# Conv's shifted copies: written once to DRAM and read back on SyncE's queue, in place of 16 copies a chunk on ScalarE's

### Which function is being tuned?

```python
mod = (jax.nn.silu(c) @ w_ada + b_ada)[:, None, :]
sh1, sc1, g1, sh2, sc2, g2 = jnp.split(mod, 6, axis=-1)
h = (_rms(x) * (1.0 + sc1) + sh1).astype(dt)
a_val, a_gate, u, ga, gb = jnp.split(h @ w_in, ..., axis=-1)
a = a_val * jax.nn.sigmoid(a_gate)
a_ext = jnp.concatenate([conv_hist.astype(dt), a], axis=1)      # 30 rows of history
conv = depthwise_conv(a_ext, conv_w, width=31) + conv_b
o_a = jax.nn.silu(layer_norm(conv) * ln_g + ln_b) @ w_conv_out
pooled = trailing_means(pool_hist, u, windows=(2, 4, 8, 16)) - u
o_b = (mix(pooled) * pool_scale) @ w_pool_out
m = jax.nn.sigmoid(ga) * o_a + jax.nn.sigmoid(gb) * o_b
x = x + g1 * (m @ w_out)
h2 = _rms(x) * (1.0 + sc2) + sh2
x = x + g2 * (jnp.square(jax.nn.relu(h2 @ w_ff1)) @ w_ff2)
y = _rms(x) * final_g
```

### Which lines change?

Each chunk that TensorE convolves is written once, all 128 channels, to a DRAM scratch, and four reads of it, each into 32 partitions, fill the same tile with the four shifts; all five transfers go through SyncE. In tiles 1 to 3 TensorE's conv of chunks 6 and 7, and their eviction and sums, move from F1's outputs 3 to 7 to its outputs 9 to 13. GpSimd loads the first half of the sample's conv history in stage A, after the modulation blocks, and VectorE's copies that append the new sample columns to it move from stage A to the first sample conv of each half. SyncE loads the pooling matrices in stage A and not at the start. The order and place of layer norm are as before.

```diff
--- before.py
+++ after.py
@@ -58,7 +58,7 @@
 dve_lvar dve_ldiag1 dve_ldiag2 dve_ltn dve_slvar dve_sldiag dve_sln dve_merge
 pool_step pool_ident pool_mask pool_acc pool_wq pool_cacc pool_ctail pool_chain pool_spool pool_msum pool_ln
 in_c in_bT in_xs in_cw in_cwr in_vec in_psc in_pm in_u in_x0 in_x1 in_sh0 in_sh1 in_sh2 in_sh3
-rep0 rep1
+rep0 rep1 wr0 wr1
 ring0 ring1 ring2 ring3 ring4 scr0 scr1 scr2 scr3 scr4 save0 save1 save2 save3 save4
 out_y0 out_y1 out_ys out_ncs out_nps out_ncp out_npp out_old_c out_old_u
 """.split()
@@ -232,6 +232,7 @@
     ncs_new = dout("ncs_new", [128, NCH * NW])
     nps_new = dout("nps_new", [128, NCH * NW])
     wscr = nc.dram_tensor("wscr", [32, 128, 4096], BF16).ap()
+    cscr = nc.dram_tensor("cscr", [len(PE_CONV), 128, AW + 2], BF16).ap()
 
     with ExitStack() as st:
         def sb(name, shape, dt=F32):
@@ -437,7 +438,7 @@
                     q.wait_ge("act_cf", cf_count(t - 1, j if t == 1 else j - 4))
                 bank_at["conv", t, j] = b
                 q.wait_ge("pool_wq", u + 1)
-                q.wait_ge(f"rep{u % 2}", 256 * (u // 2 + 1))
+                q.wait_ge(f"rep{u % 2}", 64 * (u // 2 + 1))
                 a = (rep_t0 if t == 0 else rep_cf)[u % 2]
                 for g in range(8):
                     for c in range(4):
@@ -534,8 +535,8 @@
                         hook(j)
 
             def conv_slot(t, stage, i):
-                if 0 < t < NTILES and stage == "F1" and i in (3, 5):
-                    conv_pe(PE_CONV.index((t, 6 + i // 5)))
+                if 0 < t < NTILES and stage == "F1" and i in (9, 11):
+                    conv_pe(PE_CONV.index((t, 6 + i // 11)))
 
             def stage_U(t, hook):
                 if t == 0:
@@ -992,6 +993,12 @@
             def s_conv(u):
 
                 hf, tt = divmod(u, 4)
+                for b in (2 * hf, 2 * hf + 1):
+                    if tt == 0:
+                        q.wait_ge("dve_sa", b + 1)
+                        q.wait_ge(f"in_sh{b}", 16)
+                        dve.tensor_copy(out=aes[:, 2 * b:2 * b + 2, :, HC:HC + LS],
+                                        in_=a32[:, 2 * b * NW:(2 * b + 2) * NW].rearrange("p (c n t) -> p c n t", c=2, t=LS)).then_inc(s["dve_saes"], 1)
                 cc = slice(4 * hf, 4 * hf + 4)
                 o = sct.rearrange("p (c n k) -> p c n k", n=NS, k=HC)
                 q.wait_ge("in_cw", 16)
@@ -1062,10 +1069,6 @@
                         sp = psum[bank_at["smp", "A", b]]
                         o = a32[:, 2 * b * NW:(2 * b + 2) * NW]
                         dve.tensor_tensor(out=o, in0=sp[:, 0:128], in1=ts[:, 0:128], op=ALU.mult).then_inc(s["dve_sa"], 1)
-                        q.wait_ge("dve_sa", b + 1)
-                        q.wait_ge(f"in_sh{b}", 16)
-                        dve.tensor_copy(out=aes[:, 2 * b:2 * b + 2, :, HC:HC + LS],
-                                        in_=o.rearrange("p (c n t) -> p c n t", c=2, t=LS)).then_inc(s["dve_saes"], 1)
                     hook(j)
 
             def pool_turn(t, pos):
@@ -1346,22 +1349,6 @@
                 q.wait_ge("pe_snorm_sum", m)
                 act.activation(out=sts[0:NW, 0, 0:1], in_=psum[bank_at["ssum", m]][0:NW, 0:1], func=AF.Sqrt, bias=epst[0:NW, 0:1], scale=1.0).then_inc(s["act_ssd"], 1)
 
-            def conv_rep(u):
-
-                t, j = PE_CONV[u]
-                q.wait_ge("dve_const", 1)
-                q.wait_ge("dve_a", 8 * t + j + 1)
-                if u >= 2:
-                    q.wait_ge("pe_conv", u - 1)
-                if t == 0:
-                    q.wait_ge("pool_acc", 7)
-                else:
-                    q.wait_ge("dve_ltn", 8 * t)
-                a = (rep_t0 if t == 0 else rep_cf)[u % 2]
-                for r in range(4):
-                    for c in range(4):
-                        act.dma_start(out=a[32 * r:32 * r + 32, c, :], in_=aext[32 * c:32 * c + 32, j, r:r + AR]).then_inc(s[f"rep{u % 2}"], 16)
-
             def conv_out(t, j):
                 e = cf_count(t, j) - 1
                 i = e - 8 * t
@@ -1379,10 +1366,8 @@
             def conv_slot(t, stage, i):
                 if not 0 < t < NTILES:
                     return
-                if stage == "F1" and i in (0, 1):
-                    conv_rep(PE_CONV.index((t, 6 + i)))
-                if stage == "F1" and i in (4, 6):
-                    conv_out(t, 6 + i // 6)
+                if stage == "F1" and i in (10, 12):
+                    conv_out(t, 6 + i // 12)
                 if (stage, i) in EVICT:
                     p = EVICT[stage, i]
                     conv_out(t, 2 * p)
@@ -1522,10 +1507,7 @@
                 act.activation(out=h[:, j, :], in_=cf[:, j, :], func=AF.Identity, bias=mcol(SH1, j), scale=mcol(SC1, j)).then_inc(s["act_h"], 1)
 
             def hook_A0(j):
-                if j == 6:
-                    conv_rep(0)
                 if j == 7:
-                    conv_rep(1)
                     q.wait_ge("in_pm", 16)
                     q.wait_ge("in_psc", 16)
                     for g in range(4):
@@ -1535,13 +1517,10 @@
 
             def hook_U0(j):
                 if j in (2, 4, 6):
-                    conv_rep(j // 2 + 1)
                     conv_out(0, j // 2 - 1)
 
             def hook_G00(j):
                 if j % 2 == 0:
-                    if j < 6:
-                        conv_rep(5 + j // 2)
                     conv_out(0, 3 + j // 2)
 
             dsts = {m: PLAN.index(("merge", B_PO + m)) for m in range(2)}
@@ -1718,8 +1697,8 @@
             def conv_slot(t, stage, i):
                 if not 0 < t < NTILES:
                     return
-                if stage == "F1" and i in (5, 7):
-                    j = 6 + i // 7
+                if stage == "F1" and i in (11, 13):
+                    j = 6 + i // 13
                     weights_build(PE_CONV.index((t, j)) + 2)
                     conv_add(t, j)
                 if (stage, i) in EVICT:
@@ -1857,13 +1836,14 @@
             weights_build(0)
             weights_build(1)
             ada(SC1, 0)
-            load_sh(0)
             ada(SC1, 1)
             ada(SH1, 0)
-            load_sh(1)
             ada(SH1, 1)
 
             def hook_A0(j):
+                if j == 1:
+                    load_sh(0)
+                    load_sh(1)
                 if j == 3:
                     load_sh(2)
                     load_sh(3)
@@ -1999,6 +1979,27 @@
             def ada(v, half):
                 block(("ada", ADA0 + 2 * v + half))
 
+            def conv_write(u):
+
+                t, j = PE_CONV[u]
+                q.wait_ge("dve_const", 1)
+                q.wait_ge("dve_a", 8 * t + j + 1)
+                sp.dma_start(out=cscr[u], in_=aext[:, j, :]).then_inc(s[f"wr{u % 2}"], 16)
+
+            def conv_read(u):
+
+                t, j = PE_CONV[u]
+                q.wait_ge(f"wr{u % 2}", 16 * (u // 2 + 1))
+                if u >= 2:
+                    q.wait_ge("pe_conv", u - 1)
+                if t == 0:
+                    q.wait_ge("pool_acc", 7)
+                else:
+                    q.wait_ge("dve_ltn", 8 * t)
+                a = (rep_t0 if t == 0 else rep_cf)[u % 2]
+                for r in range(4):
+                    sp.dma_start(out=a[32 * r:32 * r + 32, :, :], in_=cscr[u][:, r:r + AR].rearrange("(q c) x -> c q x", c=32)).then_inc(s[f"rep{u % 2}"], 16)
+
             def load_x(t):
                 if t >= 2:
                     q.wait_ge(f"out_y{t % 2}", 64 * (t // 2))
@@ -2046,6 +2047,12 @@
             def stage_F(t):
                 for j in range(8):
                     block(("w", B_F1 + j))
+                    if t < LAST and j == 0:
+                        conv_write(PE_CONV.index((t + 1, 6)))
+                        conv_write(PE_CONV.index((t + 1, 7)))
+                    if t < LAST and j == 1:
+                        conv_read(PE_CONV.index((t + 1, 6)))
+                        conv_read(PE_CONV.index((t + 1, 7)))
                     if t == 0 and j in (2, 5):
                         ada(G2, j // 4)
                 for j in range(8):
@@ -2059,7 +2066,6 @@
             sp.dma_start(out=flat(cw[:]), in_=cw_in).then_inc(s["in_cw"], 16)
             sp.dma_start(out=flat(vecs[:]), in_=vec_in).then_inc(s["in_vec"], 16)
             sp.dma_start(out=psc[:], in_=psc_in).then_inc(s["in_psc"], 16)
-            sp.dma_start(out=pmF, in_=pmT_in).then_inc(s["in_pm"], 16)
             ada(SC1, 0)
             ada(SC1, 1)
             ada(SH1, 0)
@@ -2069,18 +2075,34 @@
                 if j == 3:
                     q.wait_ge("dve_a", 4)
                     sp.dma_start(out=uxs[:, 0:UTOT], in_=uhist).then_inc(s["in_u"], 16)
+                    conv_write(0)
+                    conv_write(1)
+                if j == 4:
+                    sp.dma_start(out=pmF, in_=pmT_in).then_inc(s["in_pm"], 16)
                 if j == 5:
+                    conv_read(0)
+                    conv_read(1)
+                    conv_write(2)
```

(9 more changed lines are left out.)

### What does the profiler show before the change?

How to read it: one execution, slowest core, us unless ns; L and a number is a source line. 1 busy time by engine, 2 the same in 40 slices (tenths; PEclk the granted TensorE clock), 3 DMA queues, 4 the chain that set the end, 5 groups by cost and what they waited for, 6 DMA issues and landing times.

```text
span 1316.4 us, 18677 instructions; the slowest of 8 cores (1297.4 to 1316.4 us)
## 1 busy us (share of the span) xinstructions
PE 1063.0 (81%) x6163; PEld 506.8 (39%) x6274; DVE 701.3 (53%) x1088; ACT 465.3 (35%) x800; POOL 433.0 (33%) x401
## 2 busy tenths in 40 slices
PE   2465446678969999797959999699489997979995
PEld 1232223334435555343424444344234443434442
DVE  1315147234684677944698288546972886540012
ACT  2112112232617603433526414336156133326500
POOL 4202456226302215636201237372001164430011
PEclk9987778799989999988989999799789998988998
DMA  9999664369966999765775977475857733432421
GB/s 183 179 190 186 121 144 76 75 192 160 206 148 131 180 180 214 234 124 190 198 162 130 185 182 232 163 229 152 185 151 187 227 139 130 160 128 96 160 97 64
DMA packets 51533, 212.91 MB, mean 162 GB/s; under 512 B 7616, under 2 KB 15296, under 8 KB 37440
## 3 DMA queue, kind: packets, MB, share of 16 engines
q0 software_dynamic: 20304, 76.68, 36.6%
q1 hardware_dynamic: 20384, 127.28, 28.1%
q10 hardware_dynamic: 10752, 7.76, 2.3%
HBM read 237.71 MB, written 45.34 MB: 215 GB/s over the span
## 4 chain that ended last, share of the span: by engine, by line
PE 57%; DMA 13%; ACTq 8%; POOL 7%; issue 7%; DVE 5%; ACT 3%; POOLq 0%; DVEq 0%; SPq 0%
PE ps L684 17%; PE ps L663 15%; ACTq L1363 8%; PE ps L640 4%; PE ps L571 3%; DMA ring<-wblk 3%; PE ps L619 3%; PE ps L518 3%; DMA xT<-shist 3%; PE ps L523 3%; POOL tp L1744 2%; DMA tqn<-aext 2%; PE ps L596 2%; DMA cf<-aext 2%; DVE ps L988 2%
## 5 line engine op out<-in xcount | busy, mean ns | idle before, releaser
L988 DVE SCALAR_TENSOR_TENSOR ps<-aext,cw_sb,ps 128x512 f32<-128x512 bf16 x540 | 362.3, 748 | 0.2 <-DVE xs L916 0.2
L663 PE MATMUL ps<-s_t,ring 128*128 128x512 bf16 x995 | 230.8, 384 | 8.2 <-ACT r2f L1499 3.6
L684 PE MATMUL ps<-r2f,ring 128*128 128x512 bf16 x1000 | 220.4, 379 | 1.3
L1682 POOL TENSOR_TENSOR accN<-accN,tqn 128x512 f32<-128x512 f32 x84 | 107.2, 1276 | 261.9 <-ACT tqn L1318 259.0
L1658 POOL DMA_DIRECT2D ring<-wblk x72 | 52.4, 729 | 332.0 <-PE ps L663 84.6
L571 PE MATMUL ps<-h,ring 128*128 128x512 bf16 x497 | 128.0, 415 | 27.1 <-DVE dgB L858 7.5
L663 PEld LDWEIGHTS ps<-s_t,ring 128*128 128x128 bf16 x1024 | 98.6, 99 | 129.2 <-issue 19.5
L684 PEld LDWEIGHTS ps<-r2f,ring 128*128 128x128 bf16 x1024 | 99.6, 98 | 118.9
L1145 DVE SCALAR_TENSOR_TENSOR xT<-ps,modT,xT 128x512 f32<-128x512 f32 x32 | 24.0, 751 | 196.4 <-PE ps L684 196.4
L1318 ACT ACTIVATE tqn<-xT 128x512 f32<-128x512 f32 x84 | 52.0, 626 | 212.3 <-DVE xT L1145 174.7
L1498 ACT ACTIVATE ps<-ps 128x512 f32<-128x512 f32 x128 | 74.7, 583 | 126.4 <-PE ps L663 64.2
(11 more groups left out here) (166 smaller groups left out, 1200.1 us busy)
## 6 DMA issues: line engine op xcount, KB each, us to landing
ring<-wblk POOLq DMA_DIRECT2D x72, 1024.0 KB, 14.9
ring<-wscr SPq DMA_DIRECT2D x68, 1024.0 KB, 5.6
wscr<-ring SPq DMA_DIRECT2D x32, 1024.0 KB, 10.0
xT<-xin SPq DMA_DIRECT2D x8, 1024.0 KB, 13.9
yo<-xT SPq DMA_DIRECT2D x12, 512.0 KB, 2.6
tqn<-aext ACTq DMA_DIRECT2D x128, 33.8 KB, 8.1
cf<-aext ACTq DMA_DIRECT2D x96, 33.8 KB, 6.4
yo<-xT SPq DMA_DIRECT2D x8, 256.0 KB, 2.1
```

Of the source, the lines that this page charges most:

```text
L663: m = pe.matmul(psum[b][:, 0:NT], lhsT=wcol(slot, k, jj), rhs=s_t[:, k, :], start=k == 0, stop=k == 7)
L684: m = pe.matmul(psum[b][:, 0:NT], lhsT=slot[:, k * 128:(k + 1) * 128], rhs=r2f[:, k * 512:(k + 1) * 512], start=k == 0, stop=k == 31)
L988: dve.scalar_tensor_tensor(out=psum[b][:, 0:NT], in0=aext[:, j, k:k + NT], scalar=cw[:, j, k:k + 1], in1=psum[b][:, 0:NT], op0=ALU.mult, o ...
L1682: pool.tensor_tensor(out=accN[:, :], in0=accN[:, :], in1=tq[i % 2][:, :], op=ALU.add).then_inc(s["pool_acc"], 1)
```

### What were the times without the change?

| | us |
|---|---|
| time before, median of 3 | 1339.46 (1317.24 to 1441.14) |
| the profiled execution, its own time | 1317.95 |
| its span, slowest core (of 1297.4 to 1316.4) | 1316.4 |
| PE busy | 1063.0 (81%) |
| VectorE (DVE) busy | 701.3 (53%) |
| ScalarE (ACT) busy | 465.3 (35%) |
| GpSimd (POOL) busy | 433.0 (33%) |
| DMA, mean share and rate | 0.67, 162 GB/s |
| granted TensorE clock, mean of the slowest core | 0.911 |

### What did the forecast say?

The prediction took TensorE's waits for ScalarE's queue of shifted-copy issues to bound the kernel around the change. F1 40, tile 0 32 and the front 8 us make 80 us of 1316, so about 1238 us, range 1200 to 1285.

### What happened to the run time?

Change in run time: -3.2%.

The kernel after takes 1276.18 us (median of 4 runs, 1272.57 to 1335.78) against 1328.35 us before; the ratio is 0.968 (95% interval 0.963 to 0.973), so it is 3.2% or about 42 us faster. The forecast was 1238 us, 1200 to 1285, and 80 us gained: the direction was right, the gain was about half. The profiled execution took 1272.57 us and has a span of 1271.0 us (1316.4 before), at a mean granted clock of 0.922 (0.911).

The account below looks back on a forecast made before the run.

Parts of the forecast that it names:

- ScalarE's queue bounds the kernel around the change: Around the change TensorE waits for ScalarE's queue: 224 copy issues hold 8% of the chain, about 105 us, their landings 53 us.
- tile 0 gives 32 us: Tile 0, 138 to 280 us: of 59 us of idle TensorE, 32 us come back; the DMA engines are half busy (0.54).
- the front gives 8 us: Stage A: the later load removes VectorE's 19 us wait for sample history; 8 us counted, since DMA was full there.
- F1 gives back 40 of 47 us: Start of F1 in tiles 1 to 3: TensorE idles 47 us together; conv six slots later gives back 40 us.
- VectorE can lose the stalls and not become the limit: F1: VectorE uses the stalls for taps (27.6 of 29 us busy), but idles 25 us later in the same F1.
- the clock should rise from 0.76: TensorE's clock, expected to rise from 0.76; nothing was counted for it in the gain.
- The other side, reads behind saves and late saves: SyncE's queue: each of 14 chunks waits about 10 us more, 140 us against 80 gained, near 1375 us; chance of slower 0.03.
- The sum: Whole kernel: F1 40, tile 0 32 and the front 8 us, together 80 us of 1316, so about 1238 us.

### Why the prediction got the direction right and the size wrong

**The main cause.** ScalarE's 224 issues, 8% of the chain or about 105 us, are gone, as forecast, and with them TensorE's wait for ScalarE's queue; of the 45.4 us that the slowest core's span fell, 17.6 came in tile 0 and 28.9 behind it, most of it in F1, where the conv now stands six outputs later. The gain is 3.2% (ratio 0.968) and not the forecast 6%. The largest part that is missing is tile 0's, 14.4 us: the DMA engines filled up there, and the landings took the place of the issues. From 144 to 175 us their share went from 0.60 to 0.94, and from 130 to 144 us from 0.49 to 1.00. TensorE's waits ahead of tile 0's convs only fell from 44.7 to 33.3 us. With the same issues and waits but small transfers in tile 0, the waits fell to 10.4 us, and the kernel took 0.951 of the time before, 22 us less than with full copies. So it is what the copies move, on engines that were by then full, that costs those 22 us, and not the number of issues and handshakes. How they divide between the added write and the four reads was not tried.

**Step: ScalarE's queue bounds the kernel around the change.** Right. It no longer stands in the chain (8% to 0%). But 105 us of the chain gave 45 us of span: waits for transfers (13% to 17%) and for GpSimd (7% to 10%) moved up into its place.

**Step: tile 0 gives 32 us, since TensorE idles 59 of 142 us there and the DMA engines are only half busy (0.54).** This is the step that failed: 17.6 us came, the difference between stage U's start (1.1 us later than before) and PO's (16.5 us sooner). The share of 0.54 was taken for room, but the engines were half busy because everything waited for ScalarE. The weight blocks and copies that had been spread by those waits came closer together: between 111 and 175 us the kernel after moved 226, 163 and 173 GB/s in turn, about 12 MB, and the one before 195, 104 and 116, about 9 MB. In tile 0 a 136 KB write took 20.1 us to land in the median and a 135 KB read another 14.3, against 8.1 us for a direct copy of 34 KB.

**Was it the order in SyncE's queue?** The strongest rival: the save stands behind the conv's transfers in one queue. The wait is real. A save of 1 MB took 32.9 us to land instead of 11.3, and GpSimd stood on it for 47.8 us. The Trainium skill, page DMA: Bandwidth & Descriptors, section Queues, rings and completion order, says that a DMA engine takes turns between the queues with work and consumes each in order; the traces agree: with the conv's transfers on ScalarE's queue the same save landed in 12.2 us. But the convs then waited 31.1 us, stages U and G together took 153.5 us as against 153.2, and the kernel was slower (0.989). The cleaner test is the kernel with that save moved to tile 1: GpSimd was free at 93.8 us, stage PO began 4.5 us sooner on the slowest core and 7 us sooner in the median of the cores, and the kernel took the same time (0.970). The third conv then waited 16.5 us for its reads where it had waited 13.2 for GpSimd's weights. So that save's place in the queue can explain some 5 to 7 of the 14.4 us that are missing in tile 0, and it cost the kernel no time that could be measured.

**Step: the front gives 8 us, because VectorE waited 19 us for the sample history.** Wrong. The wait went and stage A was done sooner, but stage U then waited for its weight block until 111.0 us, where before it started at 109.9. The engines were full from the start to 130 us in both (share 0.93 or more). With the loads back at their old places the kernel took 0.965 of the time before, not to be told from 0.968: the deferral was worth nothing. Two megabytes more in this stretch put stage U's start off by 11.2 us.

**Step: F1 gives back 40 of 47 us.** Right in kind, too large in size: all that lies behind tile 0 gave 28.9 us, the three F1 stages 25.1 of them, and the waits ahead of their convs fell from 43.8 to 24.6 us. With the conv back at outputs 3 and 5, and the reads a block sooner, the kernel took 0.981 of the time before, so the six later slots carry 17 us. What stayed are waits of 7.6, 4.0 and 13.0 us: writes take 8.3 to 17.6 us to land there, and reads follow. The largest had a cause of its own, 2.4 MB of old state that SyncE sends just ahead of the last tile's writes; with those copies one stage later the wait was 8.6 us instead of 13.0 and the kernel took 0.959 of the time before.

**Step: VectorE can lose the stalls and not become the limit.** Right: in the second half of tile 2's F1, where VectorE was busy 23.2 of 33 us, TensorE was busy all 33. But the room was read too large. The stretch in which VectorE idled 25 of 33 us lay half in F2, which began at 740.9 us. Its idle time across the end of F1 was 28.0 us before and is 16.7 us after, and at the same distance from F1's start (695 to 728 us) it had been just as busy before, 23.4 us.

**Step: the clock should rise from 0.76.** It did not in this stretch (0.76 from 111 to 264 us); TensorE still has gaps there. No time had been counted for it. Over the whole kernel it went from 0.911 to 0.922.

**The other side, reads behind saves and late saves.** Its parts are in the trace: the save that landed 21.6 us later than before, and a write's landing ahead of each read. They ate part of the gain and not all of it. The waits ahead of tile 0's convs fell by 11.4 us and did not grow by 10 us a chunk; that this is because two chunks are in flight is an argument.

**The sum.** 17.6 - 1.1 + 28.9 = 45.4 us of span, where 32 + 8 + 40 = 80 had been forecast. Of the 34.6 us that are missing, 14.4 are tile 0's, 9.1 the front's, and 11.1 are missing from what F1 was to give.

### What carries over to other kernels?

A mean DMA share over a stretch in which everything waits for one engine isn't room: divide the bytes that the stretch must move by the rate of a full stretch, and compare that with the time that is to be left once the wait is gone. When a wait carries the name of one transfer, ask what happens if that one lands at once; here one such cure left the time as it was, and the other cost 27 us. An issue cost that is traded for landings has to be paid with distance, and moving the consumer six outputs later gave 17 us of this change.

### What was not expected of the hardware?

Small transfers on full engines take very long to land: 33.8 to 34.0 us for two 136 KB writes issued near 91 us, and 26.9 to 28.2 us for the four reads of one chunk at 156 us, where the same kind of read took 2.6 to 3.9 us at 190 us. Size is not all of it: with tile 0's writes cut to 8.5 KB they still took 11.0 to 22.5 us.

The start of stage U reacts to bytes in one direction only. Two megabytes more on ScalarE's queue delayed it by 11.2 us, and the conv's transfers on that queue by 4.8 us; but taking 1 MB of saves away (111.5 us), or most of the copies' bytes (109.7 us), hardly moved it from 111.0 us. In both slower runs a third queue was active beside SyncE's and GpSimd's. That the turns between queues leave less to GpSimd's loads then is only an argument, and the kernel before speaks against it: ScalarE's queue was active there from 92 us on, and stage U began at 109.9 us.
